# Hybrid RG-LRU / sliding-window decoder step on 8 cores: first three products by input tile, weight loads on three queues, scans without carry copies, resets on ScalarE

## What was changed

It has three parts.

1. The start. The x products of slots 0, 1 and 2 are made in one pass over the input tiles, as each tile comes (`FIRST_ORDER`), each into its own bank; the one of slot 3 takes the bank of the mean square, behind the root, and isn't cut in two by the gate products. Weight 0 is loaded ahead of the x tiles; weight 1 is issued by ScalarE, weights 2 and 3 and `w_ri` by GpSimd, 4 to 7 by SyncE behind the x tiles. The splits of weights 0 to 5 stand between the x tiles on ScalarE (weight 4 behind x tile 6, weight 5 behind x tile 7), and `w_ri` behind x tile 5; its low part is taken in four pieces.
2. The scan writes its result one slot width further on, so that its last column stands at a place of its own, and the next chunk's scan takes its start from there; the copy of the last column to `h_carry` is gone.
3. The resets are done by ScalarE, ahead of the roots.

```diff
+FIRST_SPLITS = {0: (0,), 1: (1,), 2: (2,), 3: (3,), 6: (4,), 7: (5,)}
+RI_AFTER, RI_PARTS = 5, 4
+POOL_LOADS = (2, 3)
...
+TOGETHER = RING_BANKS
+FIRST_ORDER = {0: [(0, 0)], 1: [(0, 1)], 2: [(1, 0), (1, 1), (0, 2), (1, 2)], 3: [(2, 0), (2, 1), (2, 2), (0, 3), (1, 3), (2, 3)]}
+FIRST_ORDER.update({k: [(p, k) for p in range(TOGETHER)] for k in range(4, KT)})
...
-    elif _kind == "G" and _m % 4 == 0:
+    elif _p == TOGETHER or _kind == "G" and _m % 4 == 0:
         _b = BANK_MS
...
-            load_x(0, 0)
             load_weights(0)
-            for k in range(1, KT):
+            for k in range(KT):
                 load_x(0, k)
-            for j in range(1, RING):
+            for j in range(4, RING):
                 load_weights(j)
-                if j == 3:
-                    sp.dma_start(WRI_RAW[:, 1], A["w_ri"]).then_inc(ri_in.sem, 16)
...
+            for j in POOL_LOADS:
+                nc.gpsimd.dma_start(w_raw(j), A["w_big"][j]).then_inc(w_arrived(j)[0].sem, 16)
+            nc.gpsimd.dma_start(WRI_RAW[:, 1], A["w_ri"]).then_inc(ri_in.sem, 16)
             split_low(2)
             pool.wait_ge(ri_w_hi.sem, 1)
-            nc.gpsimd.tensor_tensor(WRI[:, 1], WRI_RAW[:, 1], WRI[:, 0].bitcast(F32), ALU.subtract).then_inc(ri_w_lo.sem, 1)
+            for i in range(RI_PARTS):
+                part = slice(i * 2 * KT // RI_PARTS, (i + 1) * 2 * KT // RI_PARTS)
+                nc.gpsimd.tensor_tensor(WRI[:, 1, part], WRI_RAW[:, 1, part], WRI[:, 0, part].bitcast(F32),
+                                        ALU.subtract).then_inc(ri_w_lo.sem, 1)
+            split_low(4)
+            split_low(5)
...
-                if 0 < s < RING - 3:
-                    split_low(s + 3)
...
+            def resets(t):
+
+                n = t % KT
+                to = KT - LAG if n == 0 else KT
+                if resets_in(t):
+                    act.wait_ge(damped.sem, damped.at(t - n + to))
+                for i in resets_in(t):
+                    at = AA[:, n:to, RESETS[i][1]]
+                    nc.scalar.activation(at, at, ACT.Copy, scale=VEC[:, V_RESET + i:V_RESET + i + 1]).then_inc(reset_done.sem, 1)
+
             def lru_roots(run):
 
+                for t in run:
+                    if t % KT in (0, KT - LAG):
+                        resets(t)
                 act.wait_ge(decay_done.sem, decay_done.at(run[-1] + 1))
...
+            nc.scalar.dma_start(w_raw(1), A["w_big"][1]).then_inc(w_arrived(1)[0].sem, 16)
...
             for k in range(KT):
                 x_high(0, k)
-                if k == 0:
-                    split_high(0)
+                for j in FIRST_SPLITS.get(k, ()):
+                    split_high(j)
                 x_square(0, k)
-            split_high(1)
+                if k == RI_AFTER:
+                    act.wait_ge(ri_in.sem, ri_in.at(1))
+                    nc.scalar.activation(WRI[:, 0], WRI_RAW[:, 1], ACT.Copy).then_inc(ri_w_hi.sem, 1)
...
-            def resets(t):
-
-                g, n = divmod(t, KT)
-                to = KT - LAG if n == 0 else KT
-                for i, (chunk, col) in enumerate(RESETS):
-                    if chunk == g:
-                        at = AA[:, n:to, col]
-                        link(v.tensor_scalar(at, at, VEC[:, V_RESET + i:V_RESET + i + 1], None, ALU.mult))
-
             def scan(t):
 
                 n = t % KT
                 tr, aa, ti = lru(t)
                 dve.wait_ge(b_done.sem, b_done.at(t + 1))
-                if n in (0, KT - LAG):
-                    resets(t)
+                if resets_to(t):
+                    dve.wait_ge(reset_done.sem, reset_done.at(resets_to(t)))
...
-                v.tensor_tensor_scan(tr if t < BASE else ti, aa, ti, HC[:, n:n + 1], ALU.mult, ALU.add)\
-                 .then_inc(scanned.sem if t < BASE else lru_done.sem, 1)
-
-            def carry(t):
-
-                if t >= BASE:
-                    return
-                n = t % KT
-                dve.wait_ge(scanned.sem, scanned.at(t + 1))
-                v.tensor_copy(HC[:, n:n + 1], TR[:, n, CHUNK - 1:CHUNK]).then_inc(lru_done.sem, 1)
+                carried = HC[:, n:n + 1] if t < KT else TR[:, n, SLOT_W - 1:SLOT_W]
+                v.tensor_tensor_scan(TR[:, n, OVER:SLOT_W] if t < BASE else ti, aa, ti, carried, ALU.mult, ALU.add)\
+                 .then_inc(lru_done.sem, 1)
...
+                if 0 < s < TOGETHER:
+                    continue
                 if s == 0:
                     for k in range(KT):
-                        project(0, ready, k, k + 1, frees)
+                        for p, i in FIRST_ORDER[k]:
+                            project(p, None if p else ready, i, i + 1)
                         pe.wait_ge(squared["in0"].sem, squared["in0"].at(k + 1))
...
-                project(s, ready, 0, half, frees)
+                if s == TOGETHER:
+                    pe.wait_ge(root_done.sem, root_done.at(1))
+                    project(s)
+                else:
+                    project(s, ready, 0, half, frees)
                 if s == LAG:
-                    pe.wait_ge(ri_w_lo.sem, ri_w_lo.at(1))
+                    pe.wait_ge(ri_w_lo.sem, ri_w_lo.at(RI_PARTS))
                 if 0 <= s - LAG < TILES:
                     gate_products(s - LAG)
-                project(s, ready, half, None, frees)
+                if s != TOGETHER:
+                    project(s, ready, half, None, frees)
```

More of the change, by code:

```diff
@@ L232, with resets_in, resets_to @@
 assert [t for s in range(KT * (LAST + 2)) for t in scan_tiles(s)] == list(range(TILES))
+def resets_in(t):
+    return [i for i, (chunk, _) in enumerate(RESETS) if chunk == t // KT]
+def resets_to(t):
+    return sum(len(resets_in(u)) for u in range(t + 1) if u % KT in (0, KT - LAG))
 UNITS = NKV * OWN_BLOCKS
@@ L411, in w_arrived @@
             pair, slot, n = slot_of(j)
-            return (wp_in if pair else w_in)[slot], n + 1
+            if j in POOL_LOADS:
+                return w_pool_in[POOL_LOADS.index(j)], 1
+            return (wp_in if pair else w_in)[slot], n + 1 - int(not pair and slot in POOL_LOADS)
         def x_part(g, k, part, skip=0):
@@ L457, in build @@
         w_in = [stage(f"w_in{i}", 16) for i in range(RING)]
+        w_pool_in = [stage(f"w_pool_in{j}", 16) for j in POOL_LOADS]
         wp_in = [stage(f"wp_in{i}", 16) for i in range(PAIRS_RING)]
@@ L478, in build @@
         gate_scaled = stage("gate_scaled")
-        root_th, scanned = stage("root_th"), stage("scanned")
+        root_th, reset_done = stage("root_th"), stage("reset_done")
         b_done, lru_done = stage("b_done"), stage("lru_done")
@@ L896, in _ @@
                 x_high(0, k)
-                if k == 0:
-                    split_high(0)
+                for j in FIRST_SPLITS.get(k, ()):
+                    split_high(j)
                 x_square(0, k)
-            split_high(1)
+                if k == RI_AFTER:
+                    act.wait_ge(ri_in.sem, ri_in.at(1))
+                    nc.scalar.activation(WRI[:, 0], WRI_RAW[:, 1], ACT.Copy).then_inc(ri_w_hi.sem, 1)
             for s in range(SLOTS):
                 g, m = divmod(s, KT)
-                if 0 < s < RING - 3:
+                if RING - 5 <= s < RING - 3:
                     split_high(s + 3)
@@ L907, in _ @@
                     root(g)
[L908 to L912, removed]
                 runs = root_runs(s)
@@ L1248, in _ @@
                 x_low(0, k)
-                if k == 0:
-                    split_low(0)
-            split_low(1)
+                for j in FIRST_SPLITS.get(k, ()):
+                    split_low(j)
             for d in (15, 13, 11, 9, 7, 5, 3):
@@ L1270, in _ @@
                         tap(s, 1)
-                    carry(ripe[0])
                     scan(ripe[1])
@@ L1274, in _ @@
                         tap(s, 2)
-                    carry(ripe[1])
                     if g <= LAST:
@@ L1290, in _ @@
                         scale_gate(m)
-                    for u in ripe[:1]:
-                        scan(u)
                     if 0 <= t < TILES:
                         damp_input(t)
-                    for u in ripe[:1]:
-                        carry(u)
-                    for u in ripe[1:]:
+                    for u in ripe:
                         scan(u)
-                        carry(u)
                     if g > LAST:
@@ L1309, in _ @@
                             tap(s, k)
-                if s == 0 or RING - 5 <= s < RING - 3:
+                if RING - 5 <= s < RING - 3:
                     split_low(s + 3)
@@ L1459, in mean_square @@
                 pe.wait_ge(added[o].sem, added[o].at(count))
+                if n == 1:
+                    pe.wait_ge(proj_free.sem, proj_free.at(TOGETHER + 1))
                 if n:
```

## The computation

```python
def _mixer_a(u, h0, conv_prev, w_in, cw, cb, wr, br, wi, bi, lam, w_out):
    xg = u @ w_in                                  # u = rmsnorm(x, g)
    xb, gate = xg[..., :D_RNN], xg[..., D_RNN:]
    xc, conv_new = _causal_conv(xb, conv_prev, cw, cb)
    h, h_last = _rg_lru(xc, h0, wr, br, wi, bi, lam)
    y = (h.astype(u.dtype) * jax.nn.silu(gate)) @ w_out
    return y, h_last, conv_new

def _rg_lru(xc, h0, wr, br, wi, bi, lam):
    r = jax.nn.sigmoid(_block_diag(xf, wr, br))
    i = jax.nn.sigmoid(_block_diag(xf, wi, bi))
    log_a = -LRU_C * r * jax.nn.softplus(-lam)
    a = jnp.exp(log_a)
    b = jnp.sqrt(-jnp.expm1(2.0 * log_a)) * (i * xf)
    ...
    _, h = lax.associative_scan(combine, (a, b), axis=1)   # h[t] = a[t] h[t-1] + b[t]
```

## Where the time went without the edit

| what | value |
|---|---|
| time, median of 3 runs | 558.41 us (558.39 to 558.89) |
| time of the profiled execution | 560.14 us |
| its span, slowest core (0) | 558.4 us |
| spans of the eight cores | 548.2 to 558.4 us |
| granted TensorE clock, cores | 0.976 to 0.984 |
| TensorE busy (slowest core) | 515.7 us, 92% |
| VectorE busy | 447.8 us, 80% |
| ScalarE busy | 371.4 us, 67% |
| GpSimd busy | 259.6 us, 46% |

### Profiler output for the unedited kernel

One profiled execution on the slowest core, in us unless ns is written; L12 is line 12 of the kernel. 1 busy time (PEld: TensorE's weight loads), 2 busy tenths in 40 slices (PEclk: granted clock), 3 DMA queues, 4 the chain that ended last, 5 costly groups with the idle time before them and its releaser, 6 DMA issues.

```text
span 558.4 us, 8646 instructions; the slowest of 8 cores (548.2 to 558.4 us)
## 1 busy us (share of the span) xinstructions
PE 515.7 (92%) x3083; PEld 491.0 (88%) x3083; DVE 447.8 (80%) x718; ACT 371.4 (67%) x653; POOL 259.6 (46%) x223
## 2 busy tenths in 40 slices
PE   7779998999998999899987899999999998889993
PEld 6469988999997999799977799999999986789992
DVE  3288999989999999999799877697475889469742
ACT  4458889899778878878876345555444757458531
POOL 0056644534753365339877243423134337744531
PEclk9899999999998999899999799999999999999997
DMA  2599471130244000132323237343255522237104
GB/s 103 173 282 101 37 50 29 33 61 17 29 30 51 8 1 1 43 110 79 111 76 113 62 117 235 104 150 107 96 172 175 179 76 76 77 114 234 45 5 76
DMA packets 22226, 50.84 MB, mean 91 GB/s; under 512 B 4136, under 2 KB 12072, under 8 KB 22056
## 3 DMA queue, kind: packets, MB, share of 16 engines
q1 hardware_dynamic: 22184, 50.30, 35.2%
HBM read 48.67 MB, written 1.62 MB: 90 GB/s over the span
## 4 chain that ended last, share of the span: by engine, by line
DVE 35%; PE 32%; issue 12%; POOL 8%; ACT 6%; DMA 3%; SPq 2%; POOLq 0%; ACTq 0%; DVEq 0%
PE psum L1446 30%; DVE conv_out L1064 7%; DVE root_then_scan L1106 6%; DVE operand_a L1030 4%; POOL w_split L590 3%; DMA w_raw<-w_big 3%; DVE w_split L1041 3%; DVE psum L1075 2%; DVE inv_rms L1035 2%; POOL input_then_h L605 2%; SPq L519 2%; DVE psum L1047 2%; DVE decay L1091 2%; DVE input_then_h L1082 1%; POOL conv_lo L612 1%
## 5 line engine op out<-in xcount | busy, mean ns | idle before, releaser
L1446 PE MATMUL psum<-operand_a,w_split 128*128 128x420 f32 (+4 forms) x1392 | 268.5, 347 | 20.0 <-DVE operand_a L1030 8.0
L1446 PEld LDWEIGHTS psum<-operand_a,w_split 128*128 128x128 f32 x1392 | 249.3, 193 | 30.6 <-DVE operand_a L1030 13.0
L1446 PE MATMUL psum<-operand_b_hi,w_split 128*128 128x260 f32 (+2 forms) x576 | 123.7, 304 | 1.1 <-DVE gate_half L1120 0.9
L598 POOL TENSOR_TENSOR square_sum<-square_sum,square 128x420 f32<-128x420 f32 (+3 forms) x55 | 60.5, 1100 | 89.4 <-ACT square L756 88.1
L1446 PEld LDWEIGHTS psum<-operand_b_hi,w_split 128*128 128x128 f32 x576 | 95.6, 188 | 3.2 <-issue 2.7
L1446 PE MATMUL psum<-operand_b_lo,w_split 128*128 128x260 f32 (+2 forms) x288 | 86.8, 301 | 0.0
L1064 DVE SCALAR_TENSOR_TENSOR conv_out<-psum,vec,conv_out 128x416 f32<-128x416 f32 (+1 forms) x120 | 76.7, 639 | 8.4 <-ACT conv_out L788 6.9
L612 POOL TENSOR_TENSOR conv_lo<-conv_out,conv_hi 128x416 fp32r<-128x416 f32 (+1 forms) x40 | 44.1, 1103 | 80.6 <-ACT conv_hi L748 74.7
L1041 DVE TENSOR_TENSOR w_split<-w_raw,w_split 128x1024 fp32r<-128x1024 f32 x53 | 77.8, 1470 | 2.8 <-ACT w_split L742 2.8
L742 ACT ACTIVATE w_split<-w_raw 128x1024 fp32r<-128x1024 f32 x68 | 71.2, 1049 | 8.8 <-DMA w_raw<-w_big 8.6
L1477 PE MATMUL psum<-conv_hi,w_ri 128*128 128x416 f32 (+1 forms) x160 | 50.8, 353 | 5.3 <-DVE input_then_h L1082 3.8
(11 more groups left out here) (167 smaller groups left out, 765.0 us busy)
## 6 DMA issues: line engine op xcount, KB each, us to landing
w_raw<-w_big SPq DMA_DIRECT2D x68, 512.0 KB, 3.8
x_then_resid<-x SPq DMA_DIRECT2D x24, 210.0 KB, 6.3
w_pairs_raw<-w_pairs SPq DMA_DIRECT2D x8, 256.0 KB, 3.3
x_then_resid<-x SPq DMA_DIRECT2D x8, 208.0 KB, 12.2
x_then_resid<-x SPq DMA_DIRECT2D x8, 194.0 KB, 4.6
y_out<-x_then_resid SPq DMA_DIRECT2D x4, 260.0 KB
w_ri_raw<-w_ri SPq DMA_DIRECT2D x1, 1024.0 KB, 13.8
p_raw<-p SPq DMA_DIRECT2D x1, 388.0 KB, 7.0
```

What stands on the lines that cost most here:

```text
L598: nc.gpsimd.tensor_tensor(ACC[:, 0:w], ACC[:, 0:w], SQ[:, k % 2, 0:w], ALU.add).then_inc(added[o].sem, 1)
L1446: ins = nc.tensor.matmul(bank(p), w_part(j, part)[:, row + k, :], x, start=(k == 0 and n == 0), stop=(k == nk - 1 and n == 2))
```

## Measured

Run time went down by 1.1%.

| | before | after |
|---|---|---|
| time, median | 558.44 us | 551.96 us |
| spans of the cores, profiled execution | 548.2 to 558.4 us | 542.7 to 550.1 us |
| first gate product, latest of the eight cores | 44.86 us | 50.07 us |
| from there to the gate product of tile 39, all cores | 237.3 to 239.2 us | 226.6 to 226.7 us |

The kernel is faster by about 1%: the ratio of the times is 0.9893, with a 95% interval of 0.9877 to 0.9909, 6.5 us by the medians. The last two lines of the table are read from the timelines. Tile 39 is the last tile that has gate products, and the stretch to it is called the steady part here.

The account below looks back on a forecast made before the run. TensorE and VectorE were taken to share the limit from about 41 to 310 us, with nothing changing behind that. Sum: 558.4 - 5 (start) - 6 (steady part) = 547.4 us, 8 times in 10 between 541 and 554.

Parts of the forecast that it names:

- VectorE loses 11.5 us of resets and 4.6 us of copies: Steady part, to 310 us: VectorE is freed of 11.5 us of resets, with 2.5 us of wait, and 4.6 us of copies.
- TensorE can't gain more than it waited, 9.2 us; I take 6: 41 to 310 us: TensorE's waits for VectorE, 5.4 + 3.8 = 9.2 us, cap the gain; 6 us taken for ScalarE's resets' waits.
- the start gains 5 us; ideally the reciprocal starts at 29.5: Start: reciprocal ideally at about 29.5 us instead of 33.69; 2 us off for weight 4 and competing loads; gain about 5 us.
- with 12 more matmuls behind it: Start: 12 more matmuls, 2.3 us, are already done when the first gate product comes, which itself moves 4 us forward or more.
- The strongest way to the other side: Whole kernel: loads and weights 4 and 5 cost the start 6 us, ScalarE's resets delay roots at chunk turns; 563 us.

## Review

### Why the prediction was right in its time and wrong in its reasons

The prediction was 547.4 us, in 541 to 554; measured were 551.96 us (558.44 before; ratio 0.9893, 0.9877 to 0.9909). The direction and the range hold. But the start was forecast 5 us shorter and cost 6.1 us, and the rest was forecast 6 us shorter and gave about 13 (with the start of before, the kernel went from 558.9 to 545.8 us). That the two errors cancelled down to 4.6 us is luck.

**Main cause of the outcome.** The gain is VectorE's: from the first gate product to that of the last x tile, called the steady part here, the kernel took 237.3 to 239.2 us before and 226.6 to 226.7 after. Nearly all of it comes from the order of two operations, which the change swapped in passing when it dropped the carry copies, in lines that the printed diff leaves out: in every slot but a chunk's first, the damped input now goes ahead of the scan. With that order alone, copies and resets as before, the kernel took 548.9 us instead of 559.1. The whole scan part (new order, no copies) gave 547.5 us, and with the resets on top 545.8 us, which isn't clearly different. From that the new start took 6.1 us back.

**The step "VectorE loses 11.5 us of resets and 4.6 us of copies".** Wrong as a price. The prediction took busy time for work. A reset of 3 or 5 columns took 0.8 us on average, where one took 0.37, because it mostly waited beside GpSimd's operations, and once it was gone the scans waited there: they took 1527 ns on average instead of 1354. The resets moved alone gave 6.8 us by the medians, but on top of the scan part nothing clear. What counts is the pace: VectorE needed 51.2 and 51.6 us for each late chunk against TensorE's 46.4, with the new order 47.4 and 46.9. For one such chunk the scans went from 12.9 to 10.7 us and the low parts of x from 6.2 to 4.1. Both have two operands in SBUF. The scan took 1.71 us beside GpSimd's low part, 1.07 without it; the damped input, with one operand in PSUM, takes 0.58 beside it and 0.56 in its old place. The Trainium skill, "SBUF — State Buffer", section "SBUF: two separate sides", states this as a rule: a VectorE operation with two SBUF inputs and a GpSimd operation that reads SBUF exclude each other for a whole instruction. The times of the scan and of the damped input agree with that rule.

**The step "TensorE can't gain more than it waited, 9.2 us; I take 6".** The size was wrong: with the start of before, the steady part went from 237.3 to 239.2 us down to 225.7 to 227.4, some 11 us. TensorE's lateness behind VectorE shows only in part as waiting; the rest is matmuls at half the clock behind it: its idle time in this part fell from 9.6 to 2.1 us and its busy time from 228.2 to 223.8. At each of the two late chunk turns TensorE waited 2.23 us on core 0, and then 15 matmuls took 4.66 us instead of 2.9, with a granted clock of 0.83 over the turn; after the change these turns of 10.0 us took 5.7 and 5.5, which is 8.8 us for the two. But the length of the wait doesn't give the price: on core 5 of the same execution a wait of 2.23 us left the clock at 1.00 and the turn took 8.25 us, the clock fell a little later behind waits of 0.57 and 1.20 us, and the steady part was 237.3 us against 237.8. So VectorE set the pace, and the slow matmuls of the turn stood there in place of later waits. That TensorE's clock stands at 1.2 GHz after idle time and at 2.4 GHz when busy is what the Trainium skill, "TensorE: Matmul & The Clock Gate", section "What's actually happening", describes; here 0.19 us for a matmul became up to 0.35.

**The step "the start gains 5 us; ideally the reciprocal starts at 29.5".** Wrong in sign: the latest first gate product of the eight cores came at 50.07 us instead of 44.86, and the kernel without the new start is 6.1 us faster. The prediction named both causes, the wait for weight 4 and the competing loads, and took 2 us for them together. x tile 7 reached ScalarE at 34.93 us instead of 25.12, and the reciprocal started at 42.00. The wait for weight 4 was 4.10 us; with the splits of weights 4 and 5 put off, the tile came at 30.12 us, the first gate product 4.6 us earlier and the time fell by 1.8 us to 550.2. The new loads alone, with products and splits in the old order, brought x tile 7 at 28.55 instead of 24.51 us and the time to 552.8 us from 545.8, in part because GpSimd's low part of `w_ri` then held VectorE for 4.53 us ahead of the reciprocal. The Trainium skill, "DMA: Bandwidth & Descriptors", section "Issuing engines are not separate DMA queues", says that loads issued by several engines run on the same DMA engines and interleave. The later x tiles agree with it, but don't show it by themselves, as weight 0 also stands ahead of them.

**The step "with 12 more matmuls behind it".** They were made earlier, but brought nothing: TensorE idled 4.29 us before the first gate product, and the next 18 matmuls took 6.27 us instead of 3.4, at half the clock.

**The strongest way to the other side** (start 6 us worse, nothing won at the turns, 563 us) came true in its first half. The second half, that resets on ScalarE would delay the turns, did not: they took 5.7 and 5.5 us.

**What stays open.** How much of the 4 us by which x tile 7 comes late is due to weight 0 ahead of it, and how much to sharing, was not separated. With the new loads alone x tile 0 already came 3.9 us later on the average of the cores (9.7 us instead of 5.8), and the seven tiles behind it took 2.2 us longer. Nor was the copies' own price separated: 548.9 us with them and 547.5 us without, with intervals that overlap. That a scan waits for GpSimd is read from operations that stand side by side; no run left GpSimd's part out.

### What to carry to other kernels

Where VectorE and GpSimd both work in each round, first look at which pairs of operations stand side by side: here an operation with one operand in PSUM lost 0.02 us next to GpSimd's, and putting it there with the scan behind it was worth some 9 of the 11 us of the steady part. An operation of a few columns with a long busy time is likely a wait, and taking it off the engine can hand the wait to the next one. At a start that hangs on the arrival of tiles, look for additional loads ahead of them, and for waits for later loads in the stream that converts them: here they cost 6.1 us, though a part of such a delay may come back later, as 1.8 us for 4.6 showed.

### What was not expected of the hardware

- The pace at which the eight x tiles arrive differs by core within one execution of the kernel before: from tile 0 to tile 7 12.2 us on core 7 (5.30 to 17.47 us) and 18.3 us on core 0 (6.37 to 24.70), by the start of their high parts. Which cores are quick differs from execution to execution. The slow pace, about 2.4 us for a tile at 87 to 89 GB/s with the DMA engines busy 22 to 36% of the time from 10 to 20 us, sets the slowest core.
- A VectorE operation on 8 columns took 4.53 us beside a GpSimd operation of 4.61 us.
- TensorE waits of 2.23 us were followed by matmuls at half the clock at most of the two late turns of the kernel before, and on core 5 by matmuls at the full clock; there waits of 0.57 and 1.20 us came before the fall. The steady part differed by 0.5 us between core 5 and core 0.
